# Hybrid DeltaNet and RG-LRU layer on 8 cores: equal shares for the delta-rule units, a new order of own-token tiles, and work moved from VectorE to ScalarE

## The chip, the cores and the metric

The kernel runs on the 8 cores of one Trainium2 chip, in one launch. Each core has a matrix engine (TensorE, PE; its weight loads are PEld), a VectorE (DVE), a ScalarE (ACT), a GpSimd (POOL), a sync engine (SP) that issues most DMAs, and 16 DMA engines. Every core computes 64 of the 512 output tokens. The cores exchange nothing. The metric is the device time in microseconds of the slowest core, as a median over runs; lower is better.

## The reference

One layer, 512 tokens, model width 2048, float32:

```
h = rms_norm(x); proj = h @ w_in          # q k v z a b | xb yb | two merge gates
q,k,v = silu(conv4(qkv)); q,k = l2norm    # 8 heads of 128
g = -exp(A_log)*softplus(a+dt_bias); beta = sigmoid(b)
per head and chunk, g summed over the chunk:
  decay[i,j] = exp(g_i - g_j) for j <= i, else 0
  lower = strict_lower((k*beta) k^T * decay);  T = inverse(I + lower)
  u = T (v*beta);  w = T (k*beta*exp(g))
  v_new = u - w S;  o = (q*exp(g)) S + (q k^T * decay) v_new
  S = S*exp(g_last) + (k*exp(g_last-g))^T v_new
o_gdn = rms_norm(o) * silu(z)
RG-LRU: xc = conv4(xb)+b; r,i = sigmoid(block-diagonal(xc)); a = exp(-8 r softplus(-lam))
  h_t = a h_{t-1} + sqrt(1-a^2) i xc;  o_lru = h * gelu(yb)
x = x + (sig(gate1)*(o_gdn @ w_bg) + sig(gate2)*(o_lru @ w_bl)) @ w_out
x = x + relu(rms_norm(x) @ w_up)^2 @ w_down;  out = rms_norm(x)
```

## The kernel before, in words

Each core sees its own 64 tokens last in a window of 512, the tokens ahead of its own in front and zeros before them. The k, v and LRU inputs are needed for all 512 tokens ("wide" tiles: 128 output columns by 512 tokens, named k0-k7, v0-v7, x0-x7); everything else only for the 64 own tokens ("own" tiles of 512 columns: y, z, q, g, then l and d for the two branch projections, o, u and w for output projection and MLP).

All weights come in one stream, `w_stream`, of 480 pieces of 128 x 1024 numbers, 0.524 MB each. A piece is two halves of 512. Ahead of use, ScalarE copies it to `w_hi` in a reduced type (`split`, L963) and VectorE writes the rest `w_lo` (L1228); the split of piece n + 3 is issued as piece n starts (`LOOK`), into 4 buffers. A wide half is 12 matmuls of 512 columns (L735), in two ticks of six; an own half is two (L752).

Raw pieces land in a ring of 8 buffers (`w_raw`). Once the last wide tile, x7 (piece 150), has been multiplied, the memory of `act_hi` and `act_lo` becomes 14 further buffers (`w_more`); from piece 158 on, pieces are loaded in groups of two. A slot is refilled when its piece has been split.

The order is a plan made on the host (`build_schedule`). `SEGMENTS` lists wide and own tiles that are interleaved. The plan walks through "ticks" with estimated costs and hangs jobs of the other engines on them; every engine walks the same plan in order, so a job that waits holds up what is behind it on that engine, splits included. The jobs:

- `conv`: for each k and v tile, `xpad_t` from the bank (L1320), four taps into `y_t` (L1235, L1237), a SiLU, for k the L2 norm, and a store to `kv_scratch`. `CONV_AT` holds the offsets of its stages.
- `decay`: projection and functions for g and beta, on 16 partitions.
- `lru`: the recurrence of one x tile, stages 0 to 9. Stages 4 and 5 are two matmuls in one bank (L905, L909). The last stage (L1409) gives `lru_ready`.
- `invert` and `apply`: the delta rule in 8 units (two groups of four heads by four chunks of 128), stages 0 to 12 and 0 to 4. The inverse starts from the exact inverse of the 2x2 diagonal blocks and doubles the block five times. Each doubling is a group of matmuls (L761), `prod_e` on VectorE (L1462), another group, a subtraction (L1472) and a transpose (L1473). "Step 7.3" below is invert stage 3 of unit 7.
- `fold`: turns the result of an own tile, which holds two partial sums for each token, into 64 tokens (L922).
- `gated` 0 builds `lru_s` for the l tiles once all recurrences are done; on SP the same job waits for `lru_ready` and loads x1. `gated` 1 builds `o_s` for the d tiles.

Units start at ticks that follow the segments; a unit's steps are spread evenly over its own window:

```
starts = [tick_of[begin] + 2 for begin, _ in spans[1:]] + [first_tick[of_name["l", 2]], merge - 4]
while cum[starts[0]] < cum[tick_of[spans[0][1]]] + 9.0:
    starts[0] += 1
```

Of the kernel before, what the change touches and what calls it, by code (L numbers as in the profile page):

```python
# [30 lines left out]
P = 128  # L31
# [68 lines left out]

# [8 lines left out]

CONV_AT = {"k": (0, 0.8, 1.8, 3.0, 4.6, 6.0, 7.4, 9.8, 11.5, 13.0, 14.5), "v": (0, 0.8, 1.8, 3.0, 4.6, 6.0, 7.4)}  # L110
LRU_AT = (0, 0.8, 1.8, 3.0, 6.2, 7.4, 8.6, 9.8, 10.8, 12.0)
# [30 lines left out]
def build_schedule():  # L142
# [88 lines left out]
    for m, (kind, index, _, _, last) in enumerate(tiles):  # L231
        end = end_tick[last]
        if m == 0:
            put("norm", 0, end, (0, 6.0))
        if (kind, index) == ("v", 0):
            put("decay", 0, end, (6.0, 8.0, 17.0, 19.0, 22.0, 28.0, 34.0))
        if kind in "kv":
            conv_read = put("conv", m, max(end, conv_read), CONV_AT[kind])[5]
        elif kind == "x":

            assert index == 0 or end >= lru_end, (index, end, lru_end)

            hurry = 0.45 if index == HEADS - 1 else 1.0
            lru_end = put("lru", m, end, [hurry * at for at in LRU_AT])[-1]
        else:
            put("fold", m, end, FOLD_AT if end < merge else FOLD_AT_LATE)
            if kind == "q":
                put("qnorm", index, end, (5.0, 6.5, 8.5, 10.0))
        if kind in "ow" and index == DB - 1:
            put("norm", 1 + "ow".index(kind), end, (3.6, 4.5))  # L250

    cost = [cum[0]] + [later - before for before, later in zip(cum, cum[1:])]
    starts = [tick_of[begin] + 2 for begin, _ in spans[1:]] + [first_tick[of_name["l", 2]], merge - 4]
    while cum[starts[0]] < cum[tick_of[spans[0][1]]] + 9.0:

        starts[0] += 1
    for u, (begin, end) in enumerate(zip(starts, starts[1:])):
# [61 lines left out]
def build_program(nc, x_t, w_stream, w_ab_in, ab_par_in, par_in, conv_par_in, token_mask_in, lru_w_a, lru_w_x, out):  # L319
    ctx = ExitStack()  # L320
    with ctx:
# [3 lines left out]
        def sem(name):  # L325
            return ctx.enter_context(nc.semaphore(name))
# [183 lines left out]
        def updates_before(u):  # L510
            return u - u // CHUNKS
# [127 lines left out]
        def _(pool):  # L639
# [14 lines left out]
                                    base=-NB, pattern=[[-1, NB]], channel_multiplier=1).then_inc(const_ready, 1)  # L654
            chain.then(nc.gpsimd.memset(causal[:, :], 1.0))
            chain.then(nc.gpsimd.memset(pairs[:, :], 0.0))
            later = pairs[:, :].rearrange("p (b h) -> p b h", h=2)[:, :, 1]
            chain.then(nc.gpsimd.affine_select(out=later, in_=later, compare_op=ALU.not_equal, fill=1.0, base=0,
                                               pattern=[[-2, P // 2]], channel_multiplier=1))
            chain.then(nc.gpsimd.memset(level[:, :, :], 1.0))  # L660
            for n, s in enumerate(LEVELS):
# [287 lines left out]
        def _(act):  # L949
# [272 lines left out]
        def _(dve):  # L1222
# [89 lines left out]
            def conv(m, s):  # L1312
# [4 lines left out]
                if s == 0:  # L1317
# [93 lines left out]
            def invert(u, s):  # L1411
                g, c, last = unit_of(u)
                xts, sc = xts_of[u % 2], sc_of[:, u % 2]
                if s == 0:
# [17 lines left out]
                    chain.then(tt(decay[:, :, :], g_bc[:, :, :], per_head(sc[:, 1, :]), ALU.subtract))  # L1432
                    ts(decay[:, :, :], decay[:, :, :], 0.0, None, ALU.min).then_inc(diff_ready, 1)
                elif s == 1:
                    dve.wait_ge(exp_ready, 2 * (u + 1) + lasts_before(u) + int(last))
                    chain.then(stt(out=sc[:, 7, :], in0=sc[:, 6, :], scalar=-2.0, in1=sc[:, 4, :], op0=ALU.mult, op1=ALU.mult))
                    if last:
# [10 lines left out]
                elif s == 2:  # L1448
# [18 lines left out]
                elif s >= 4 and s % 2 == 0:  # L1467
# [9 lines left out]
                if s == 6:  # L1477

                    dve.wait_ge(vt_done, u + 1)
                    if u:  # L1480
                        dve.wait_ge(xr_done, u)
                    tt(rhs[:, :, :], bank4(B_XT), per_head(sc[:, 6, :]), ALU.mult).then_inc(vt_used, 1)
                elif s == 10:
                    dve.wait_ge(kt_done, u + 1)
                    if last:
                        tt(attn[:, :, :], attn[:, :, :], bank4(B_XT, TO), ALU.mult).then_inc(kt_used, 1)
                    else:
                        if u:

                            dve.wait_ge(state_done, updates_before(u))  # L1490
                        tt(kd[:, :, :], bank4(B_XT), per_head(sc[:, 3, :]), ALU.mult).then_inc(kt_used, 1)
                    if c == 0:
# [213 lines left out]
```

## Time and profile before

| | before |
|---|---|
| median of 3 runs | 1165.84 us (1164.23 to 1166.12) |
| profiled execution | 1170.48 us, span of its slowest core (core 1) 1168.5 us |
| spans of the cores | 1154.8 to 1168.5 us |
| busy, share of the span | PE 87%, PEld 66%, DVE 77%, ACT 59%, POOL 1% |
| DMA | 271.96 MB, mean 233 GB/s |

The profiled execution's time is a little longer than its span, which runs from the first to the last instruction of a core. Busy shares are means over stages with different limits, so the table alone doesn't say what bounds the kernel.

### The profile page before, as it was taken

Reading aid. Unit: us, or ns where it says so; the run is one execution under the profiler, and the core shown is the slowest. Engines: PE = TensorE matmul, PEld = TensorE weight load, DVE = VectorE, ACT = ScalarE, POOL = GpSimd, SP = SyncE. Lnnn points to the kernel's source line nnn. Section 1 sums busy time; section 2 is a strip of 40 time slices with the busy share of each in tenths; the row PEclk is TensorE's granted clock in tenths of the full one; section 3 lists DMA queues with packets and bytes.
Section 4 is the critical chain, followed back from the end, with each engine's and each line's share of the span. In section 5 each row is a group of like instructions: output and inputs, shape, how many; then the busy total and the mean of one; then the engine's idle time right before and its main releaser. Section 6 shows DMA issues by size and latency. Waiting matters only on the chain.

```text
span 1168.5 us, 13141 instructions; the slowest of 8 cores (1154.8 to 1168.5 us)
## 1 busy us (share of the span) xinstructions
PE 1019.0 (87%) x4744; PEld 770.6 (66%) x4744; DVE 896.6 (77%) x1142; ACT 692.8 (59%) x842; POOL 16.1 (1%) x46
## 2 busy tenths in 40 slices
PE   4999899989999989889898698999978878777777
PEld 3776688877877778777776586576656555444455
DVE  4874878677687779878866668999877877777776
ACT  4763534443434366565535557889877776666664
POOL 2000000000000000000000000000000000000000
PEclk9999989989899899999978798999998998999998
DMA  9632758284737448675725797999999999999994
GB/s 262 192 113 65 219 164 224 84 198 116 218 100 209 134 126 217 172 213 157 182 78 151 238 341 249 334 343 339 336 341 333 339 340 333 337 341 338 335 336 165
DMA packets 70224, 271.96 MB, mean 233 GB/s; under 512 B 8688, under 2 KB 27248, under 8 KB 49168
## 3 DMA queue, kind: packets, MB, share of 16 engines
q1 hardware_dynamic: 68816, 266.86, 74.0%
q0 software_dynamic: 1344, 4.26, 0.9%
q8 instruction: 38, 0.62, 0.2%
q14 instruction: 26, 0.21, 0.1%
HBM read 266.31 MB, written 4.78 MB: 232 GB/s over the span
## 4 chain that ended last, share of the span: by engine, by line
PE 34%; DMA 29%; DVE 22%; ACT 8%; issue 6%; SPq 1%; DVEq 0%; ACTq 0%
DMA w_more<-w_stream_in 16%; PE ps L735 14%; DMA w_raw<-w_stream_in 14%; DVE w_lo L1228 9%; PE ps L752 7%; PE ps L761 6%; ACT w_hi L963 4%; DVE y_t L1237 2%; PE ps L922 2%; PE ps L755 1%; PE ps L848 1%; DVE s_t L1407 1%; SPq L591 0%; PE ps L892 0%; PE ps L909 0%
## 5 line engine op out<-in xcount | busy, mean ns | idle before, releaser
L1228 DVE TENSOR_TENSOR w_lo<-w_raw,w_hi 128x1024 fp32r<-128x1024 f32 x270 | 324.2, 1222 | 117.0 <-ACT w_hi L963 114.8
L963 ACT ACTIVATE w_hi<-w_raw 128x1024 fp32r<-128x1024 f32 x270 | 277.4, 1052 | 183.7 <-PE ps L752 71.9
L1228 DVE TENSOR_TENSOR w_lo<-w_more,w_hi 128x1024 fp32r<-128x1024 f32 x210 | 248.8, 1221 | 57.0 <-ACT w_hi L963 56.3
L963 ACT ACTIVATE w_hi<-w_more 128x1024 fp32r<-128x1024 f32 x210 | 214.4, 1054 | 72.7 <-DMA w_more<-w_stream_in 53.3
L735 PE MATMUL ps<-act_hi,w_hi 128*128 128x512 f32 x384 | 170.0, 443 | 17.9 <-DVE w_lo L1228 14.3
L735 PE MATMUL ps<-act_hi,w_lo 128*128 128x512 f32 x384 | 158.8, 414 | 0.0
L735 PE MATMUL ps<-act_lo,w_hi 128*128 128x512 f32 x384 | 158.7, 413 | 0.0
L752 PE MATMUL ps<-w_hi,u_s 128*128 128x512 f32 x256 | 115.2, 450 | 37.9 <-DVE w_lo L1228 37.7
L752 PE MATMUL ps<-w_hi,own_s 128*128 128x512 f32 x288 | 128.2, 445 | 11.3 <-DVE w_lo L1228 9.3
L752 PE MATMUL ps<-w_hi,h_s 128*128 128x512 f32 x256 | 112.7, 440 | 14.2 <-DVE w_lo L1228 14.1
L752 PE MATMUL ps<-w_lo,own_s 128*128 128x512 f32 x288 | 117.8, 409 | 0.0
L752 PEld LDWEIGHTS ps<-w_hi,u_s 128*128 128x128 f32 x256 | 49.6, 194 | 86.2 <-DVE w_lo L1228 78.9
L752 PE MATMUL ps<-w_lo,u_s 128*128 128x512 f32 x256 | 103.5, 404 | 0.0
L752 PE MATMUL ps<-w_lo,h_s 128*128 128x512 f32 x256 | 103.4, 404 | 0.0
L735 PEld LDWEIGHTS ps<-act_hi,w_hi 128*128 128x128 f32 x384 | 77.1, 201 | 38.0 <-issue 15.6
L735 PEld LDWEIGHTS ps<-act_lo,w_hi 128*128 128x128 f32 x384 | 77.0, 200 | 18.0 <-issue 2.9
L735 PEld LDWEIGHTS ps<-act_hi,w_lo 128*128 128x128 f32 x384 | 76.3, 199 | 18.7
L752 PEld LDWEIGHTS ps<-w_hi,h_s 128*128 128x128 f32 x256 | 50.0, 195 | 49.8 <-DVE w_lo L1228 41.6
L752 PEld LDWEIGHTS ps<-w_hi,own_s 128*128 128x128 f32 x288 | 57.0, 198 | 36.3 <-DVE w_lo L1228 21.1
L922 PE MATMUL ps<-fold,own_sum 128*128 128x64 f32 x368 | 54.5, 293 | 15.8 <-ACT own_sum L1126 10.5
L922 PEld LDWEIGHTS ps<-fold,own_sum 128*128 128x128 f32 x368 | 50.5, 206 | 25.5 <-ACT own_sum L1126 15.3
L752 PEld LDWEIGHTS ps<-w_lo,own_s 128*128 128x128 f32 x288 | 57.0, 198 | 14.5 <-issue 1.4
(273 smaller groups left out, 1236.8 us busy)
## 6 DMA issues: line engine op xcount, KB each, us to landing
w_more<-w_stream_in SPq DMA_DIRECT2D x105, 1024.0 KB, 9.3
w_raw<-w_stream_in SPq DMA_DIRECT2D x158, 512.0 KB, 7.2
w_raw<-w_stream_in SPq DMA_DIRECT2D x56, 1024.0 KB, 9.3
kv_scratch<-s_t POOLq DMA_DIRECT2D x16, 256.0 KB, 3.3
x_raw<-x_t_in SPq DMA_DIRECT2D x3, 1024.0 KB, 15.2
g_bc<-gb_scratch SPq DMA_DIRECT2D x8, 256.0 KB, 7.8
b_bc<-gb_scratch SPq DMA_DIRECT2D x8, 256.0 KB, 11.4
ks<-kv_scratch SPq DMA_DIRECT2D x8, 256.0 KB, 3.1
```

Of the source, the lines that this page charges most:

```text
L735: mm = nc.tensor.matmul(ps[:, bank, :], wt[:, n % SPLIT, w], a[:, k, :], start=first and kk == 0 and i == 0, stop=last and kk == WIDE_K - ...
L752: mm = nc.tensor.matmul(ps[:, bank, :], a[:, k0, :, :].rearrange("p s t -> p (s t)"), w, start=first and i == 0, stop=last and i == 1)
L755: mm = nc.tensor.matmul(ps[0:2 * NB, B_N, :], bef_s[:, k0, :, :].rearrange("p s t -> p (s t)"), w, start=first and i == 0, stop=last and i ...
L761: mm = nc.tensor.matmul(out4[:, h, :], lhs[:, h, :], rhs[:, h], start=True, stop=True)
L848: mm = nc.tensor.matmul(ps[0:2 * HEADS, B_N, :], wt[:, w], a[:, k, :], start=k == 0 and j == 0, stop=k == KT - 1 and j == 2)
L922: mm = nc.tensor.matmul(ps[:, bank, f * width + n0:(f + 1) * width], own_sum[:, i % 2, f * P:(f + 1) * P], fold[:, :], start=True, stop=True)
L963: run(w_hi[:, n % SPLIT, :], raw(n), ACT.Copy).then_inc(w_hi_ready, 1)
L1228: tt(w_lo[:, n % SPLIT, :], raw(n), w_hi[:, n % SPLIT, :].bitcast(F32), ALU.subtract)\
L1237: tap = stt(out=y, in0=padded[:, at + j:at + j + n], scalar=weight(j), in1=y if j else bias, op0=ALU.mult, op1=ALU.add)
L1407: chain.then(nc.vector.tensor_tensor_scan(tla[:, :], decayed, thi[:, :], 0.0, ALU.mult, ALU.add))
```

## The change

Five edits.

1. The units get equal shares of the time (by the plan's cost estimates) from 9 after the end of the first segment to 9 before the merge.
2. The own tiles are ordered anew. y0 and y1 move from the first segment to the second, which leaves the first with wide tiles alone; z0, q0, z1 and q1 go one each to v4 to v7; g4 to g6 with x0 and x1.
3. The causal mask moves into the exponent. It holds 0 or -1000 and is applied by a minimum in front of the exponential, where it was a product behind it.
4. The first inverse writes only the odd columns on VectorE (half width); ScalarE copies the even columns from the identity.
5. ScalarE takes the first tap of each k and v convolution, and the scaled copies of the transposed v and k (`rhs`, `kd`), each in four instructions of 128x128. The other taps of a conv come 0.4 to 1.0 later in the plan.

```diff
 SEGMENTS = [
-    ("k0 k1 k2 k3 v0 v1 v2 v3", "y0 y1"),
-    ("k4 k5 k6 k7", "z0"),
-    ("v4", "z1 q0-"),
-    ("v5 v6", "-q0 g4"),
-    ("v7 x0", "q1 g5-"),
-    ("x1 x2", "-g5 g6 g7"),
-    ("x3 x4", "g0 g1"),
-    ("x5 x6 x7", "g2"),
+    ("k0 k1 k2 k3 v0 v1 v2 v3", ""),
+    ("k4 k5 k6 k7", "y0 y1"),
+    ("v4", "z0"),
+    ("v5", "q0"),
+    ("v6", "z1"),
+    ("v7", "q1"),
+    ("x0 x1", "g4 g5 g6"),
+    ("x2 x3", "g7 g0-"),
+    ("x4 x5", "-g0 g1"),
+    ("x6 x7", "g2"),
     ("", "g3 l0 l1 l2 l3"),
 ]
+UNITS_END = 9.0
...
-CONV_AT = {"k": (0, 0.8, 1.8, 3.0, ...), "v": (0, 0.8, 1.8, 3.0, ...)}
+CONV_AT = {"k": (0, 1.8, 2.6, 3.4, ...), "v": (0, 1.8, 2.6, 3.4, ...)}
...
-            put("decay", 0, end, (6.0, 8.0, 17.0, 19.0, 22.0, 28.0, 34.0))
+            put("decay", 0, end, (8.5, 10.0, 17.0, 19.0, 22.0, 28.0, 34.0))
...
-    starts = [tick_of[begin] + 2 for begin, _ in spans[1:]] + [first_tick[of_name["l", 2]], merge - 4]
-    while cum[starts[0]] < cum[tick_of[spans[0][1]]] + 9.0:
-        starts[0] += 1
+    first_at, last_at = cum[tick_of[spans[0][1]]] + 9.0, cum[merge - 4] - UNITS_END
+    starts = [next(at for at in range(len(cum)) if cum[at] >= first_at + u * (last_at - first_at) / UNITS)
+              for u in range(UNITS + 1)] + [merge - 4]
...
 # ScalarE, conv
+                if s == 0:
+                    act.wait_ge(bank_free[bank], uses + 1)
+                    run(y_t[:, :], xpad_t[0][:, 0:T], ACT.Copy, scale=conv_par[:, first:first + 1]).then_inc(tap_ready, 1)
 # ScalarE, invert
+                elif s == 1:
+                    run(odd_of(xts_of[u % 2][:, :, :], 0), half_heads(odd(ident[:, :], 0)), ACT.Copy)\
+                        .then_inc(xts_even_ready, 1)
+                elif s == 6:
+                    act.wait_ge(vt_done, u + 1)
+                    for h in range(GH):
+                        inst = run(rhs[:, h, :], bank4(B_XT)[:, h, :], ACT.Copy, scale=sc[:, 6, h:h + 1])
+                    inst.then_inc(vt_used, 1)
+                elif s == 10 and not last:
+                    act.wait_ge(kt_done, u + 1)
+                    for h in range(GH):
+                        inst = run(kd[:, h, :], bank4(B_XT)[:, h, :], ACT.Copy, scale=sc[:, 3, h:h + 1])
+                    inst.then_inc(kt_used, 1)
 # VectorE, conv
+                if s == 1:
+                    dve.wait_ge(tap_ready, i + 1)
-                if s < CONV:
+                if 1 <= s < CONV:
 # VectorE, invert
-                    ts(decay[:, :, :], decay[:, :, :], 0.0, None, ALU.min).then_inc(diff_ready, 1)
+                    tt(decay[:, :, :], decay[:, :, :], all_heads(causal[:, :]), ALU.min).then_inc(diff_ready, 1)
...
-                    chain.then(tt(decay[:, :, :], decay[:, :, :], all_heads(causal[:, :]), ALU.mult))
...
-                    chain.then(tt(xts[:, :, :], lt[:, :, :], all_heads(pairs[:, :]), ALU.mult))
-                    chain.then(tt(xts[:, :, :], all_heads(ident[:, :]), xts[:, :, :], ALU.subtract))
+                    chain.then(tt(xts_odd, odd_of(lt[:, :, :]), half_heads(odd(pairs[:, :])), ALU.mult))
+                    chain.then(tt(xts_odd, xts_odd, half_heads(odd(ident[:, :])), ALU.add))
+                    dve.wait_ge(xts_even_ready, u + 1)
...
-                    tt(rhs[:, :, :], bank4(B_XT), per_head(sc[:, 6, :]), ALU.mult).then_inc(vt_used, 1)
...
-                        tt(kd[:, :, :], bank4(B_XT), per_head(sc[:, 3, :]), ALU.mult).then_inc(kt_used, 1)
```

## Rows read from the trace of the kernel before

**Rows 1.** Spans and mean granted clock by core.

```profile
core 1: 1168.5 us, clock 0.946
```

**Rows 2.** Windows, core 1; the first row names the columns.

```profile
core 1: us, PE busy (x) PEld busy (x) DVE busy (x) ACT busy (x) POOL busy (x), PEclk, DMA share, GB/s
...
144.00:158.00 14.00, 12.03 (x43) 9.59 (x44) 13.16 (x23) 2.80 (x4) 1.57 (x3) 0.64 0.49 141
158.00:616.00 458.00, 430.49 (x2266) 353.02 (x2265) 347.89 (x534) 216.78 (x268) 4.88 (x9) 0.95 0.59 161
...
626.00:660.00 34.00, 23.14 (x110) 17.64 (x108) 26.50 (x41) 17.82 (x24) 0.00 (x0) 0.79 0.73 232
660.00:708.00 48.00, 39.29 (x238) 33.60 (x238) 35.35 (x49) 27.05 (x34) 0.00 (x0) 0.89 0.88 278
708.00:740.00 32.00, 29.03 (x125) 21.94 (x126) 28.89 (x35) 22.61 (x28) 0.00 (x0) 0.91 0.97 308
740.00:1140.00 400.00, 333.11 (x1293) 218.40 (x1293) 327.61 (x304) 303.14 (x352) 0.00 (x0) 0.97 1.00 338
```

**Rows 3.** Chain that ended last: start us, us, what.

```profile
622.93 2.80 PE ps L735 x12
...
625.73 1.80 PE ps L761 x16
...
707.63 7.39 DMA w_raw<-w_stream_in
...
1141.65 10.40 DMA w_more<-w_stream_in
```

**Rows 4.** Timeline, SP queue: start, us, instruction.

```profile
628.62 18.38 SPq L552 DMA_DIRECT2D w_more<-w_stream_in  x7
...
658.66 0.66 SPq L631 DMA_DIRECT2D x<-x_t_in  x1
```

**Rows 5.** Timeline, VectorE: start, us, instruction, [idle before].

```profile
136.57 3.34 DVE L1247 RECIPROCAL ab<-ab 16x512 f32<-16x512 f32 x1
...
631.12 0.69 DVE L1390 TENSOR_TENSOR xpad_t<-ps,rstd 128x512 f32<-128x512 f32 x1
...
640.89 0.43 DVE L1433 TENSOR_SCALAR decay<-decay 128x512 f32<-128x512 f32 x1
...
647.62 1.23 DVE L1228 TENSOR_TENSOR w_lo<-w_more,w_hi 128x1024 fp32r<-128x1024 f32 x1 [6.30 <-ACT w_hi L963]
```

**Rows 6.** Timeline, matrix engine: rows with a wait ahead of them.

```profile
145.97 0.79 PE L752 MATMUL ps<-w_hi,own_s 128*128 128x512 f32 x1 [5.43 <-DVE w_lo L1228]
...
191.65 1.05 PE L884 MATMUL ps<-ones,th_t 128*128 128x1 f32 x8 [1.10 <-ACT th_t L1019]
...
608.29 1.97 PE L761 MATMUL ps<-prod_e,xts 128*128 128x64 f32 x8 [2.83 <-DVE prod_e L1462]
```

**Rows 7.** Instructions by form, 0 to 710 us: count | busy us, mean ns | idle.

```profile
L1228 DVE TENSOR_TENSOR w_lo<-w_raw,w_hi 128x1024 fp32r<-128x1024 f32 x166 | 201.2, 1221 | 90.1 <-ACT w_hi L963 88.6
...
L963 ACT ACTIVATE w_hi<-w_raw 128x1024 fp32r<-128x1024 f32 x166 | 171.8, 1052 | 152.1 <-PE ps L752 70.9 <-PE ps L735 33.0 <-PE ps L755 25.6
...
L1098 ACT ACTIVATE vnew<-ps 128x512 f32<-128x512 f32 x8 | 4.7, 582 | 1.8 <-PE ps L761 1.7
...
L1235 DVE TENSOR_SCALAR y_t<-xpad_t,conv_par 128x512 f32<-128x512 f32 x16 | 7.8, 487 | 0.6
...
L1454 DVE TENSOR_TENSOR xts<-lt,pairs 128x512 f32<-128x512 f32 x8 | 5.5, 692 | 0.3
...
L1482 DVE TENSOR_TENSOR rhs<-ps,sc 128x512 f32<-128x512 f32 x8 | 5.2, 653 | 0.0
...
L1044 ACT ACTIVATE y_t<-token_mask,par 128x512 f32<-128x512 f32 x8 | 5.8, 721 | 18.7 <-DVE s_t L1400 18.7
...
L1433 DVE TENSOR_SCALAR decay<-decay 128x512 f32<-128x512 f32 x8 | 3.4, 427 | 0.3
...
L1476 DVE TENSOR_TENSOR xts<-xts,ps 128x256 f32<-128x256 f32 x8 | 3.3, 416 | 0.2
...
L1139 ACT ACTIVATE zs<-ps 128x256 f32<-128x256 f32 x2 | 0.8, 384 | 3.6 <-PE ps L922 3.6
```

More of the change, by code:

```diff
@@ L70 @@
 CONV_PARS = CONV * 3 * HEADS
+MASKED = -1000.0
 HALF = 512
@@ L108 @@
 WIDE = "kvx"
-CONV_AT = {"k": (0, 0.8, 1.8, 3.0, 4.6, 6.0, 7.4, 9.8, 11.5, 13.0, 14.5), "v": (0, 0.8, 1.8, 3.0, 4.6, 6.0, 7.4)}
+CONV_AT = {"k": (0, 1.8, 2.6, 3.4, 4.6, 6.0, 7.4, 9.8, 11.5, 13.0, 14.5), "v": (0, 1.8, 2.6, 3.4, 4.6, 6.0, 7.4)}
 LRU_AT = (0, 0.8, 1.8, 3.0, 6.2, 7.4, 8.6, 9.8, 10.8, 12.0)
@@ L440, in build_program @@
         kk_done, vt_done, kt_done, ks_done = sem("kk_done"), sem("vt_done"), sem("kt_done"), sem("ks_done")
+        xts_even_ready, tap_ready = sem("xts_even_ready"), sem("tap_ready")
         lt_ready, last_cleared, last_ready, xs_ready = sem("lt_ready"), sem("last_cleared"), sem("last_ready"), sem("xs_ready")
@@ L494, in blocks, with odd, odd_of, half_heads @@
             return slice(index * FB, (index + 1) * FB)
+        def odd(mask, at=1):
+            return mask.rearrange("p (b two) -> p b two", two=2)[:, :, at]
+        def odd_of(tile3d, at=1):
+            return tile3d.rearrange("p h (b two) -> p h b two", two=2)[:, :, :, at]
+        def half_heads(mask):
+            return mask.unsqueeze(1).to_broadcast([P, GH, P // 2])
         def half_of(tile3d, n, odd=0):
@@ L654, in _ @@
                                     base=-NB, pattern=[[-1, NB]], channel_multiplier=1).then_inc(const_ready, 1)
-            chain.then(nc.gpsimd.memset(causal[:, :], 1.0))
+            chain.then(nc.gpsimd.memset(causal[:, :], 0.0))
             chain.then(nc.gpsimd.memset(pairs[:, :], 0.0))
-            later = pairs[:, :].rearrange("p (b h) -> p b h", h=2)[:, :, 1]
-            chain.then(nc.gpsimd.affine_select(out=later, in_=later, compare_op=ALU.not_equal, fill=1.0, base=0,
+            later = odd(pairs[:, :])
+            chain.then(nc.gpsimd.affine_select(out=later, in_=later, compare_op=ALU.not_equal, fill=-1.0, base=0,
                                                pattern=[[-2, P // 2]], channel_multiplier=1))
@@ L669, in _ @@
                     pattern=[[2 * s, P // (2 * s)], [0, s]], channel_multiplier=-1))
-            nc.gpsimd.affine_select(out=causal[:, :], in_=causal[:, :], compare_op=ALU.is_ge, fill=0.0,
+            nc.gpsimd.affine_select(out=causal[:, :], in_=causal[:, :], compare_op=ALU.is_ge, fill=MASKED,
                                     base=0, pattern=[[1, P]], channel_multiplier=-1).then_inc(masks_ready, 1)
@@ L1008, in conv @@
                 i = CONV_TILES.index(m)
+                kind, head, bank, uses, _ = TILES[m]
+                if s == 0:
+                    first = "qkv".index(kind) * HEADS + head
+                    act.wait_ge(bank_free[bank], uses + 1)
+                    if i == 0:
+                        act.wait_ge(conv_par_loaded, 16)
+                    else:
+                        act.wait_ge(s_ready, i)
+                    run(y_t[:, :], xpad_t[0][:, 0:T], ACT.Copy, scale=conv_par[:, first:first + 1]).then_inc(tap_ready, 1)
                 if s == 4:
@@ L1084, in invert @@
                         run(e_g[:, :, 0:TO], g_bc[:, :, P - TO:P], ACT.Exp).then_inc(exp_ready, 1)
+                elif s == 1:
+                    if u >= 2:
+                        act.wait_ge(vnew_done, u - 1)
+                    else:
+                        act.wait_ge(const_ready, 4)
+                    run(odd_of(xts_of[u % 2][:, :, :], 0), half_heads(odd(ident[:, :], 0)), ACT.Copy)\
+                        .then_inc(xts_even_ready, 1)
+                elif s == 6:
+                    act.wait_ge(vt_done, u + 1)
+                    if u:
+                        act.wait_ge(xr_done, u)
+                    for h in range(GH):
[3 more added lines that the diff above has]
+                    act.wait_ge(kt_done, u + 1)
+                    if u:
+                        act.wait_ge(state_done, updates_before(u))
+                    for h in range(GH):
+                        inst = run(kd[:, h, :], bank4(B_XT)[:, h, :], ACT.Copy, scale=sc[:, 3, h:h + 1])
+                    inst.then_inc(kt_used, 1)
                 elif s == 3:
@@ L1453, in invert @@
                     dve.wait_ge(lt_ready, u + 1)
-                    chain.then(tt(xts[:, :, :], lt[:, :, :], all_heads(pairs[:, :]), ALU.mult))
-                    chain.then(tt(xts[:, :, :], all_heads(ident[:, :]), xts[:, :, :], ALU.subtract))
+                    xts_odd = odd_of(xts[:, :, :])
+                    if u >= 2:
+                        dve.wait_ge(vnew_done, u - 1)
+                    chain.then(tt(xts_odd, odd_of(lt[:, :, :]), half_heads(odd(pairs[:, :])), ALU.mult))
+                    chain.then(tt(xts_odd, xts_odd, half_heads(odd(ident[:, :])), ALU.add))
+                    dve.wait_ge(xts_even_ready, u + 1)
                     nc.vector.transpose(flat(xs), flat(xts)).then_inc(xs_ready, 1)
@@ L1476, in invert @@
                         tt(part, part, compact(bank4(B_XT, P // 2), n), ALU.subtract).then_inc(x_ready, 1)
[L1477 to L1481, printed above, removed]
[L1482 to L1484 removed]
+                if s == 10:
                     if last:
+                        dve.wait_ge(kt_done, u + 1)
                         tt(attn[:, :, :], attn[:, :, :], bank4(B_XT, TO), ALU.mult).then_inc(kt_used, 1)
[L1487 to L1491 removed]
                     if c == 0:
```

## The prediction, made before the change was run

> **What bounds the kernel now.** I read five views in this order. The cores' spans first: core 1 is the slowest at 1168.5 us [rows 1], and the argument is made on it. The windows then show two regimes [rows 2]. From 13 to 626 us the matrix engine does the wide tiles: it is busy 430 of 458 us in the longest stretch and the DMA share is 0.59, so the streams wait for compute. From 740 to 1140 us the DMA share is 1.00 at 338 GB/s: compute waits for weights. Between the two stand 114 us in which neither is full. The chain of waits says the same from the other end: its last long link is a weight group landing at 1152.05, and 16.5 us of closing work follow [rows 3].
>
> What is fixed is the hand-over. The last wide matmul ends at 625.7 [rows 3]; only then may the 14 extra buffers (w_more) be filled, the first being issued at 628.6 [rows 4]. 322 pieces of 0.524 MB are left, at 338 GB/s 499.5 us. So
>
> time = T (end of the wide tiles) + what follows it, now 1168.5 - 625.7 = 542.8.
>
> In the 114 us after T the queues moved 34 x 0.232 + 48 x 0.278 + 32 x 0.308 = 31.1 MB [rows 2], which at 338 GB/s takes 92: 22 us of the stream were lost, and the floor of the second part is 521. Where they went: the SP queue issues seven groups from 628.6 on, reaches the job `gated` and stands until lru_ready, when it loads x1 at 658.66 [rows 4]. And the vector engine, which must finish that recurrence, idles 6.3 us before 647.62, just after the exponent inputs of unit 7 at 640.89 [rows 5]: ScalarE waited for the start of unit 7, so its weight copies came late, and VectorE then waited for them. Later the o_s of unit 7 comes only when the matrix engine is already at `d`, and the ring of 22 pieces fills once more until the link that starts at 707.63 [rows 3].
>
> **The change, part by part.** From the two schedules I counted, for each stretch of pieces, instructions times the means of [rows 7]; a matmul of 512 columns costs 2.80 / 12 = 0.233 us, a group of eight in a unit 1.80 / 2 = 0.90 [rows 3].
>
> *Equal shares.* Unit 7 now starts at piece 141 instead of 154, unit 6 at 126 instead of 139. At T, steps 7.2 to 7.7 are done, where before 6.10 was the last. So 13.5 groups (6.11 two, 6.12, apply 6.0 to 6.3, 7.2 to 7.7 with the transpose) move ahead of T: +12.2 us on T. Behind T there is left for pieces 152 to 175: matrix engine 37 us (was 47), VectorE 42 (was 57), ScalarE 40 (was 42). Recurrence 7 starts at T, as recurrence 6 now ends before it, where it began 5.4 us late, at 631.12 [rows 5], and took 27.5 us from there to the load of x1. Without the 6.3 us idle, and with 7.8 to 7.10 (3 us of VectorE) beside it in place of 7.0 to 7.2 (7 us), it takes 17 to 18. The seven groups of w_more take 7 x 3.1 = 22 us to stream, so `gated` no longer starves the queue, or by 1 or 2 us. Afterwards the ring asks that split 175 is done by about T + 60; 42 us of vector work at the 1.3 by which such stretches run over their work gives 55. I take 3 of the 22 us as lost still (filling the queue, x1 itself): **-19**. Bounds: -22 if nothing is lost, -8 if the ring fills again as at 700 to 708.
>
> *Reordered own-token tiles.* The first stretch is wide tiles alone, y0 and y1 come with k4 to k7. The count of own tiles ahead of x7 is the same, so no matmul is added. The decay job, 8 us of VectorE from 136.57 without a split between [rows 5], now falls at pieces 11 to 15, four wide ticks (5.6 us) each, where a split may be 14 us late. Before it stood where pieces are short: the matrix engine waited 5.43 us at 145.97 [rows 6] and the clock of 144 to 158 was 0.64, another 0.36 x 14 = 5.0 [rows 2]. That goes: **-10.4** (bounds 0 and -10.4). Against it, g4 to g6 with x0 and x1 make the densest stretch, pieces 80 to 107: VectorE 74 us (28 splits x 1.22, 1.3 recurrences, the steps of 1.2 units, the taps of q1 and the end of v7) to the matrix engine's 68. Before, the densest stretch had 66 to 61. Over all stretches VectorE exceeds by 10.4 instead of 5.0: **+5.4** (bounds 0 and +10). Recurrence steps 4 and 5 fall in one tick for x2, x3, x4 and x7 instead of x4 and x7, and the second then waits for ScalarE: **+2** (0 to +5).
>
> *Less VectorE work.* Per unit: the min against the mask 0.43 to 0.69, one product less (-0.69), two of 0.69 to half width (0.42, nearest row L1476; bounds 0.35 and 0.69), rhs off (-0.65): -1.6 x 8. kd off, 6 x 0.65; sixteen first taps off, 16 x 0.49. In all -25 us, where VectorE is busy 348 of 458 in the longest stretch [rows 2]. It is not the bound, so it counts only where the matrix engine waits for a late VectorE result. Between 158 and 616 the engine idles 27.5 us, 25.9 of it in 14 waits of 0.9 to 3.5, of which the first and the last are shown; six, like the last, wait for prod_e [rows 2, 6], and the clock of 0.95 costs 23 more. Of these 50 I take a quarter, as a quarter of the waits' cause moves away: **-12** (bounds 0 and -25).
>
> *ScalarE's new work.* Taps 16 x 0.72; even copies 8 x 0.38; rhs and kd 14 x 4 copies of 128x128, a form no row shows. From 0.582 at 512 columns and 0.384 at 256, 128 columns give 0.285; the 256-column row is the upper bound, and I take 0.33. In all 33 us, on an engine busy 217 of 458 [rows 2]: hidden by that idle time, **0**. The cover fails where ScalarE stands in front of a weight copy: the tap waits for VectorE's xpad_t, the rhs copies for the transpose, and the copy of piece n + 3 is queued behind, then VectorE's w_lo, then the matrix engine. Bounds 0 and +35.
>
> The row of the old tap (0.49) against ScalarE's 0.72 for as many elements says that ScalarE is the dearer place [rows 7]. The Trainium skill, ScalarE: Activation LUTs, "Rules for kernel authors", says the same of products: keep them on VectorE. By its "What ACT_TABLE_LOAD costs" a copy with a pointer scale takes 279 + 0.833 x 128 = 386 ns, overlapping 93, so four are 1.27 us and the 14 sets 17.8, an estimate from that page. The sum stays 0 by it, as the rule prices the engine and not the wait.
>
> PE-side sum on T: +12.2 - 10.4 + 5.4 + 2 - 12 = -2.8, T about 623. With -19 behind it: -21.8. The profiled execution took 1170.48 us for a span of 1168.5; the median of the runs is 1165.84, 4.6 below it, and the same shift is kept. 1165.84 - 21.8 = **1144.0 us**.
>
> **Rivals.**
> 1. *The hand-over improves, the wide part does not.* The waits at prod_e return at other places, the dense stretch costs +10 and nothing of the 50 us goes: T + 12.2 - 10.4 + 10 + 2 = +14; with -19, 1161. For it: a wait arises wherever a unit step shares a tick with another job, and there are as many steps. Against: 25 us less on VectorE. Chance 0.17.
> 2. *The hand-over is lost again.* T at -3 but only -8 behind: 1155. It needs the recurrence to take over 28 us or unit 7's apply steps to stall. For it: each apply step crosses PE and ScalarE, and the clock was 0.79 and 0.89 here. Chance 0.13.
> 3. *The wide part smooths out.* Half of the 50 us goes and the dense stretch hides: T -10; with -21, 1135. Chance 0.17.
> 4. *Slower: ScalarE's queue.* The 38 new stops (16 taps, 8 even copies, 14 scaled sets) each hold back the next weight copy. In a run of own pieces the split of n + 3 has 3 x 0.93 us, of which 1.05 and 1.22 are the two halves of it: 0.5 us of slack. If each stop costs the matrix engine its 1.3 us less that slack and a matching share of lowered clock, 1.0, that is +38 and the time 1182. It decides from 0.6 us a stop on. Against it: in wide stretches the slack is over 10 us, and ScalarE idles half the time. Chance 0.08.
> 5. *No effect*, the gains and a part of rival 4 cancelling within 0.2%: 0.04.
>
> Forecast 0.41. The range from 1131 (rival 3 with both its bounds) to 1161 (rival 1) leaves out rivals 4, 5 and the ends of others, about 0.2. A change within 0.2% (2.3 us) is about what a measurement of this kernel can't tell from none. Faster 0.88, same 0.04, slower 0.08.
>
> **What would show it.** T, the end of the last wide matmul, at 612 to 633, and 520 to 526 us from there to the end. w_more issued at T with no stand of SP near T + 20; lru_ready at T + 18 to 24. DMA share near 1.00 from T + 5 on. No wait over 2 us at pieces 20 to 30. VectorE 25 us less busy, ScalarE 33 more. Idle of w_lo for w_hi (the copies late) not larger. I am wrong if T lies beyond 640, or if the stretch behind T still takes over 535.

## The result, and the profile after: 1168.7 us, slower by 0.3%

The changed kernel takes 1168.7 us (median of 14 runs), the kernel before, on the same chips, 1165.7 (14 runs). The ratio is 1.003 [1.0021, 1.0039]: 0.3% slower, where 1144.0 us and a gain were forecast, and outside the range. (Executions in which one die ran at a visibly lower clock are left out of all ratios, and the means over the cores leave out two cores each in the profiles of e7, e9 and e13 (cores 6 and 7) and e10 (cores 0 and 1), whose granted clock up to the end of the wide tiles was 0.88 to 0.90 where the others had 0.92 or more.) The profiled execution took 1168.43 us; its slowest core is core 2.

First the cores, then the windows of core 2 with stretches that answer to those of [rows 2], moved with the end of the wide tiles.

```profile
core 2: 1166.4 us, clock 0.953
```

```profile
core 2: us, PE busy (x) PEld busy (x) DVE busy (x) ACT busy (x) POOL busy (x), PEclk, DMA share, GB/s
144.00:158.00 14.00, 9.14 (x34) 6.97 (x33) 10.28 (x19) 6.12 (x9) 1.13 (x2) 0.88 0.53 94
158.00:631.00 473.00, 436.12 (x2360) 358.14 (x2359) 349.55 (x543) 249.55 (x355) 4.34 (x8) 0.96 0.64 168
641.00:675.00 34.00, 27.30 (x127) 21.14 (x127) 27.68 (x37) 20.63 (x24) 0.00 (x0) 0.85 0.91 281
675.00:700.00 25.00, 22.08 (x121) 17.74 (x120) 19.33 (x20) 19.63 (x26) 0.00 (x0) 0.96 1.00 342
...
740.00:1130.00 390.00, 324.41 (x1250) 214.84 (x1248) 316.02 (x293) 291.64 (x339) 0.00 (x0) 0.96 1.00 340
```

The DMA share is 0.91 in the first 34 us behind the wide tiles (it was 0.73), then 1.00 (0.88): the hand-over improved. But it starts later. The matrix engine's last wide matmul, and SP's timeline, which answers to [rows 4]:

```profile
641.75 0.40 PE L749 MATMUL ps<-act_hi,w_lo 128*128 128x512 f32 x1
```

```profile
642.21 15.60 SPq L566 DMA_DIRECT2D w_more<-w_stream_in  x7
665.54 0.67 SPq L645 DMA_DIRECT2D x<-x_t_in  x1
```

w_more is issued 13.6 us later than before on the slowest cores, x1 only 23.3 behind it, where it was 30.0. Over all eight cores, one profiled execution each:

| mean of 8 cores, us | before | after |
|---|---|---|
| T, end of the last wide matmul | 622.6 | 640.9 |
| from T to the end | 540.6 | 521.6 |
| D, start of the first d piece (176) | 705.0 | 701.0 |
| span | 1163.1 | 1162.5 |

Behind T 19.0 us were won, as much as forecast. T itself rose by 18.3 instead of falling by 2.8, and took it all back. These means end even; that the timed slowest core is 0.3% slower is finer than two single profiles show.

Where T went shows on three engines. First the matrix engine's waits in the stretch where it had stood 5.43 us for the decay job [rows 6]:

```profile
151.97 0.80 PE L749 MATMUL ps<-act_hi,w_hi 128*128 128x512 f32 x1 [4.86 <-DVE w_lo L1275]
165.19 1.98 PE L775 MATMUL ps<-ks 128*128 128x128 f32 x8 [4.12 <-DMA vs<-kv_scratch]
```

Then ScalarE and VectorE just before the first of them:

```profile
142.97 0.63 ACT L1034 ACTIVATE th_t<-y_t 128x512 f32<-128x512 f32 x1 [11.59 <-DVE y_t L1284]
...
148.92 0.72 ACT L1031 ACTIVATE y_t<-xpad_t,conv_par 128x512 f32<-128x512 f32 x1 [4.37 <-DVE xpad_t L1367]
149.54 1.04 ACT L977 ACTIVATE w_hi<-w_raw 128x1024 fp32r<-128x1024 f32 x1
```

```profile
132.48 3.34 DVE L1294 RECIPROCAL ab<-ab 16x512 f32<-16x512 f32 x1
...
146.33 0.17 DVE L1292 TENSOR_SCALAR lam<-lam 128x8 f32<-128x8 f32 x1
...
148.19 0.69 DVE L1367 TENSOR_TENSOR xpad_t<-ps,rstd 128x512 f32<-128x512 f32 x1
150.69 1.23 DVE L1275 TENSOR_TENSOR w_lo<-w_raw,w_hi 128x1024 fp32r<-128x1024 f32 x1 [1.80 <-ACT w_hi L977]
```

Read it in order of time. The decay job has VectorE from 131.3 to 140.7, with the reciprocal in it, and ScalarE stands 11.59 us behind it, for the y_t of a conv. So VectorE is late, and works through small instructions on `lam` before it comes to xpad_t. ScalarE has its new tap (L1031) at the head of its queue and stands 4.37 us for that xpad_t. Only then comes the weight copy, then w_lo, which VectorE in turn had to wait for, and the matrix engine has lost 4.86 us. ScalarE stood still in front of work that it could have done. This wait is there on all eight cores, 4.4 to 4.9 us at piece 19. It has two causes: the decay job, which has moved and has not become harmless, and the tap, which passes VectorE's lateness on to the weight copies. In e4 below, without the tap, no wait over 2 us stands here. The Trainium skill, PSUM — Partial Sum Buffer, "Engine vs sequencer instructions", says that ScalarE's, VectorE's and GpSimd's queues are strictly first in, first out; the order of these rows agrees.

The groups by form, core 2, 0 to 710 us, which answer to [rows 7] (count | busy us, mean ns | idle before them, and what ended it):

```profile
L1275 DVE TENSOR_TENSOR w_lo<-w_raw,w_hi 128x1024 fp32r<-128x1024 f32 x166 | 201.0, 1221 | 119.7 <-ACT w_hi L977 118.1
L1031 ACT ACTIVATE y_t<-xpad_t,conv_par 128x512 f32<-128x512 f32 x16 | 11.6, 723 | 56.8 <-DVE xpad_t L1367 56.8
L1122 ACT ACTIVATE rhs<-ps,sc 128x128 f32<-128x128 f32 x32 | 9.1, 365 | 2.8 <-PE ps L807 2.8
L1130 ACT ACTIVATE kd<-ps,sc 128x128 f32<-128x128 f32 x24 | 6.8, 365 | 0.8 <-PE ps L817 0.8
L1114 ACT ACTIVATE xts<-ident 128x256 f32<-128x256 f32 x8 | 3.4, 429 | 0.2
L1505 DVE TENSOR_TENSOR xts<-lt,pairs 128x256 f32<-128x256 f32 x8 | 3.4, 427 | 0.3
```

The work was priced well: 11.6 + 9.1 + 6.8 + 3.4 = 30.9 us on ScalarE where 33 were forecast. (Neighbouring rows overlap, as 148.92 + 0.72 and 149.54 do: in the means of the cores ScalarE as a whole was busy 25.5 us more, and VectorE 24.4 less.) Each scaled copy of 128x128 took 0.365 us, where 0.33 was taken. By the Trainium skill (ScalarE: Activation LUTs, "What ACT_TABLE_LOAD costs") the estimate was 0.386; the row lies between the two. What was not priced is the last column. Sixteen taps were busy 11.6 us and cost ScalarE 56.8 us of standing still, while the 56 scaled copies cost 3.6. And VectorE's idle for late copies rose from 88.6 us [rows 7] to 118.1.

### The profile page after: what moved, and what is told of

Same layout as the page of the kernel before. It is cut to its first block, busy times and chain, and to the rows that moved or that the text cites. A ratio compares the mean times of both kernels' runs of the same rounds, so it can differ in the third digit from the quotient of the medians.

```text
span 1166.4 us, 13211 instructions; the slowest of 8 cores (1157.5 to 1166.4 us)
## 1 busy us (share of the span) xinstructions
PE 1013.5 (87%) x4744; PEld 766.9 (66%) x4744; DVE 872.6 (75%) x1104; ACT 718.3 (62%) x922; POOL 16.1 (1%) x46
## 4 chain that ended last, share of the span: by engine, by line
DMA 37%; PE 29%; DVE 19%; ACT 7%; issue 6%; SPq 1%; DVEq 0%; ACTq 0%
DMA w_more<-w_stream_in 21%; DMA w_raw<-w_stream_in 15%; PE ps L749 11%; DVE w_lo L1275 8%; PE ps L766 6%; PE ps L775 5%; ACT w_hi L977 4%; DVE y_t L1284 2%; PE ps L936 2%; PE ps L769 1%; PE ps L862 1%; DVE s_t L1456 1%; PE ps L923 1%; PE ps L898 1%; ACT L1098 1%
## 5 line engine op out<-in xcount | busy, mean ns | idle before, releaser
L749 PE MATMUL ps<-act_hi,w_hi 128*128 128x512 f32 x384 | 164.4, 428 | 22.0 <-DVE w_lo L1275 19.8
L749 PE MATMUL ps<-act_lo,w_hi 128*128 128x512 f32 x384 | 155.5, 405 | 0.0
L749 PE MATMUL ps<-act_hi,w_lo 128*128 128x512 f32 x384 | 155.4, 405 | 0.0
L766 PE MATMUL ps<-w_lo,h_s 128*128 128x512 f32 x256 | 105.9, 414 | 0.0
L749 PEld LDWEIGHTS ps<-act_hi,w_lo 128*128 128x128 f32 x384 | 74.6, 194 | 18.3
L936 PEld LDWEIGHTS ps<-fold,own_sum 128*128 128x128 f32 x368 | 51.2, 211 | 36.9 <-ACT own_sum L1173 25.5
L766 PEld LDWEIGHTS ps<-w_hi,own_s 128*128 128x128 f32 x288 | 56.8, 197 | 25.0 <-DVE w_lo L1275 12.3
```

What stands on the lines that cost most here:

```text
L749: mm = nc.tensor.matmul(ps[:, bank, :], wt[:, n % SPLIT, w], a[:, k, :], start=first and kk == 0 and i == 0, stop=last and kk == WIDE_K - ...
L766: mm = nc.tensor.matmul(ps[:, bank, :], a[:, k0, :, :].rearrange("p s t -> p (s t)"), w, start=first and i == 0, stop=last and i == 1)
L936: mm = nc.tensor.matmul(ps[:, bank, f * width + n0:(f + 1) * width], own_sum[:, i % 2, f * P:(f + 1) * P], fold[:, :], start=True, stop=True)
```

## The experiments

Fifteen kernels, each timed in five rounds beside the kernel before. T and D are means over the cores, as above (over six cores in e7, e9, e10 and e13). The kernels ran on different chips, so times are compared by the ratio to the kernel before on the same chip.

| kernel | ratio to before | T | D | T to end |
|---|---|---|---|---|
| before | 1 | 622.6 | 705.0 | 540.6 |
| changed | 1.0030 [1.0021, 1.0039] | 640.9 | 701.0 | 521.6 |
| e1 shares | 0.9974 [0.9961, 0.9988] | 634.4 | 697.8 | 527.6 |
| e2 order | 1.0067 [1.0038, 1.0096] | 631.0 | 712.5 | 539.1 |
| e3 engines | 1.0056 [1.0035, 1.0077] | 628.0 | 710.9 | 541.5 |
| e7 no taps | 0.9968 [0.9944, 0.9991] | 614.5 | 696.8 | 539.6 |
| e8 no scaled copies | 1.0059 [1.0029, 1.0090] | 628.0 | 710.2 | 540.9 |
| e13 late tap | 0.9952 [0.9931, 0.9972] | 614.9 | 697.7 | 539.7 |
| e6 old unit places | 1.0141 [1.0118, 1.0165] | 640.1 | 720.6 | 540.2 |
| e9 thin dense | 1.0034 [1.0013, 1.0056] | 640.4 | 699.8 | 522.4 |
| e10 | 0.9945 [0.9933, 0.9958] | 628.7 | 693.7 | 526.4 |
| e14 early order | 0.9979 [0.9969, 0.9989] | 632.3 | 696.5 | 526.9 |
| e15 late order | 1.0071 [1.0058, 1.0084] | 646.1 | 705.1 | 522.5 |
| e4 changed, no taps | 0.9933 [0.9918, 0.9948] | 630.5 | 690.8 | 521.4 |
| e16 changed, late tap | 0.9924 [0.9902, 0.9947] | 630.3 | 691.4 | 522.7 |
| e17 first unit later | 0.9891 [0.9867, 0.9915] | 624.9 | 686.4 | 522.4 |
| e18 last unit later too | 0.9831 [0.9808, 0.9854] | 618.9 | 684.6 | 523.7 |

**The three parts alone (e1, e2, e3).** e1 is the kernel before with the new `starts`.

```diff
-    starts = [tick_of[begin] + 2 for begin, _ in spans[1:]] + ...
+    starts = [next(at for at in range(len(cum)) if cum[at] >= first_at + u * (last_at - first_at) / UNITS)
```

> The kernel before with only the equal shares of the units. Theory A (the two ends are coupled: the work up to the first d tile is one sum, so what moves ahead of T, the end of the wide tiles, comes off behind it): T later by 10 to 14 us, 16 to 20 us less from T to the end, the time within 3 us of 1165.7. Rival B (the shares by themselves win, and another edit spoils it): T later by under 5 us, the time 1148 to 1158. Rival C (the shares are what costs): the time over 1170.

e2 is the kernel before with the new `SEGMENTS` and decay offsets, each unit starting at its old piece.

> The kernel before with only the new order of the own tiles and the later start of the decay job; the units begin at the same pieces as before. Theory A: no matmul is added, one stall of 5 us goes and others come, 1163 to 1169. Rival: the order is what costs T (a dense stretch at pieces 80 to 107, the first unit's inputs late), then T is later by 6 us or more and the time over 1171. Rival by the prediction: the decay stall goes for nothing, T earlier by 5 to 10.

e3 is the kernel before, to the tick, with all edits of the engines' code (mask, half inverse, ScalarE's taps and scaled copies).

> The kernel before, same plan to the tick, with only the engine edits (mask in the exponent, half-width first inverse, ScalarE taps and scaled copies). Theory A (the matrix engine waits for the length of a step's chain, not for VectorE's load): VectorE 25 us less busy, idle of the matrix engine up to the first d tile within 4 us of 59, the time 1162 to 1168. Rival D (ScalarE stands at taps and copies, the prediction's fourth rival): idle larger by 5 or more, the time over 1170. The prediction's own step: idle and clock loss smaller by 12, the time 1152 to 1158.

The shares gain 0.26%. In e1 T rises by 11.8, close to the 12.2 us of moved work, and 13.0 come back behind T, less than the 16 to 20 expected. The order costs 0.67% when the units stay where they were, with T 8.4 us later: the rival that named the order. The engine edits, which take 23 us of work off VectorE (mean of the cores), cost 0.56%, as rival D said.

**Which engine edit (e7, e8).** e7 is e3 with the first tap back on VectorE; e8 is e3 with `rhs` and `kd` back on VectorE.

```diff
 # e7, ScalarE and VectorE
-                    run(y_t[:, :], xpad_t[0][:, 0:T], ACT.Copy, scale=...).then_inc(tap_ready, 1)
-                    dve.wait_ge(tap_ready, i + 1)
-                if 1 <= s < CONV:
+                if s < CONV:
```

> As e3_engines (engine edits alone, plan of before), with the first taps back on VectorE; mask, half-width inverse and scaled copies on ScalarE stay. Theory E (the taps are what costs in the engine edits: ScalarE waits for xpad_t in front of the conv's chain and of the weight copies, and 4.5 of the 6.5 us lie in pieces 0 to 31): within 2.5 us of the kernel before, pieces 0 to 31 back at 151 us from 156. Rival F (the scaled copies cost): it stays over 1.004 of before.

> As e3_engines, with rhs and kd back on VectorE and the taps still on ScalarE. Theory E: no faster than e3_engines, ratio 1.004 to 1.007. Rival F: ratio under 1.002, and e7 is the slow one.

Without ScalarE's taps the loss of 0.56% is a gain of 0.32%, a little more than theory E allowed, and T falls by 13.5 us. Without the scaled copies nothing changes: T is 628.0 in both. Both edits move products from VectorE to ScalarE, and the scaled copies are the larger one (15.9 us of ScalarE time, the taps 11.6).

**The engine's time or its wait (e13).** e3, with ScalarE's tap at the conv's stage 1 instead of 0, when xpad_t is long written.

```diff
-                if s == 0:
+                if s == 1:
                     first = "qkv".index(kind) * HEADS + head
...
-                if s == 1:
+                if s == 2:
                     dve.wait_ge(tap_ready, i + 1)
-                if 1 <= s < CONV:
-                    tap = taps(..., col, (s,))
+                if 2 <= s < CONV:
+                    tap = taps(..., col, (1,) if s == 2 else (2, 3))
```

> The kernel of the old order with all engine edits (1.0056), where ScalarE's tap is asked for one stage later in the plan (after VectorE has long written xpad_t), VectorE's tap 1 with stage 2, its taps 2 and 3 with stage 3. ScalarE does the same work, but no longer stands waiting for xpad_t in front of a weight copy. Theory of the wait in the queue: 0.997 to 1.000, like the kernel without ScalarE taps (0.9968), and ScalarE's idle for xpad_t nearly gone. Rival, that it is the engine's time (0.72 us a tap in front of a copy): 1.003 to 1.006 still.

0.9952, better than the range of the theory: the whole cost is gone, with the same sixteen instructions on ScalarE. The groups of core 2 over the whole run, of e3:

```profile
L1030 ACT ACTIVATE y_t<-xpad_t,conv_par 128x512 f32<-128x512 f32 x16 | 11.6, 724 | 53.6 <-DVE xpad_t L1366 53.5
L1283 DVE SCALAR_TENSOR_TENSOR y_t<-xpad_t,conv_par,y_t 128x512 f32<-128x512 f32 x48 | 35.7, 745 | 3.7 <-ACT y_t L1030 2.6
L1274 DVE TENSOR_TENSOR w_lo<-w_raw,w_hi 128x1024 fp32r<-128x1024 f32 x270 | 324.0, 1221 | 145.0 <-ACT w_hi L976 143.6
```

of e13:

```profile
L1030 ACT ACTIVATE y_t<-xpad_t,conv_par 128x512 f32<-128x512 f32 x16 | 11.5, 720 | 17.9 <-DVE xpad_t L1366 17.7 <-ACT rs_t L1047 0.2
L1274 DVE TENSOR_TENSOR w_lo<-w_raw,w_hi 128x1024 fp32r<-128x1024 f32 x270 | 323.9, 1221 | 123.8 <-ACT w_hi L976 122.1
```

and of e7, which has no tap on ScalarE:

```profile
L1265 DVE TENSOR_TENSOR w_lo<-w_raw,w_hi 128x1024 fp32r<-128x1024 f32 x270 | 324.2, 1221 | 119.1 <-ACT w_hi L976 116.8
```

The tap is as long in e13 as in e3 (720 ns), but its wait for xpad_t falls from 53.5 to 17.7 us, and VectorE's wait for late copies from 143.6 to 122.1, nearly to the 116.8 of e7. VectorE's own wait for the tap was only 2.6 us in e3 (L1283), so it isn't that either. It is the wait at the head of ScalarE's queue, not the work.

**The same in the changed kernel (e4, e16).** e4 is the changed kernel without ScalarE's taps, e16 the changed kernel with them a stage later; the edits are those of e7 and e13.

> The changed kernel with the first tap of each k and v convolution back on VectorE; all else as changed. My theory, that ScalarE's tap is what turns the change from a gain into a loss (0.9% between the two kernels of the old order that differ in it): ratio to before 0.993 to 0.997, T 8 to 12 us earlier than in the changed kernel's 640.9 (mean over cores). Rival, that the new order's dense runs of pieces leave no cover for any of it and the taps count only in the old order: 1.001 to 1.004. Rival, that VectorE is the bound in the new order, so that 8 us more on it cost: 1.006 or more.

> The changed kernel, ScalarE's tap asked for one stage later (as in the late-tap kernel of the old order). Theory, that standing in front of weight copies for xpad_t is the whole cost of the taps in the changed kernel too: 0.993 to 0.995, like the changed kernel with its taps on VectorE (0.9933), idle of ScalarE for xpad_t from 57 us down to under 25. Rival, that in the new order's dense runs the 0.72 us of each tap counts: 0.998 to 1.003.

0.9933 and 0.9924, alike within their intervals, and T falls by 10.4 and 10.6 us. So this one wait, 1.0% or 11 us, is what makes the changed kernel slower than the one before. In e16 the taps' wait is 6.5 us, with the tap as long as ever:

```profile
L1031 ACT ACTIVATE y_t<-xpad_t,conv_par 128x512 f32<-128x512 f32 x16 | 11.4, 714 | 6.5 <-DVE xpad_t L1367 6.5
```

**What the order costs (e6, e9, e10, e14, e15).** e6 is the changed kernel with each unit at its piece of before. e9 moves g4 out of the densest stretch. e10 is the old order with equal shares and all engine edits but the taps; e14 and e15 give it the early and the late part of the new order.

```diff
 # e6
-    starts = [next(... equal shares ...)] + [merge - 4]
+    starts = [next(at for at, tick in enumerate(ticks) if tick[0] >= n)
+              for n in (35, 48, 63, 79, 95, 119, 139, 154, 168)] + [merge - 4]
 # e9
-    ("v6", "z1"), ("v7", "q1"), ("x0 x1", "g4 g5 g6"),
+    ("v6", "z1 g4-"), ("v7", "-g4 q1"), ("x0 x1", "g5 g6"),
 # e14, on e10
-    ("k0 k1 k2 k3 v0 v1 v2 v3", "y0 y1"), ("k4 k5 k6 k7", "z0"),
+    ("k0 k1 k2 k3 v0 v1 v2 v3", ""), ("k4 k5 k6 k7", "y0 y1 z0"),
-            put("decay", 0, end, (6.0, 8.0, ...
+            put("decay", 0, end, (8.5, 10.0, ...
 # e15, on e10: y0 y1 first, k4 to k7 alone, from v4 on as changed
```

> The changed kernel with the units starting at the pieces of before (35, 48, 63, 79, 95, 119, 139, 154), all else kept. Theory A: T earlier by 10 to 14 us, 10 to 20 us more from T to the end, the time 1165 to 1172. Rival (the larger unit load ahead of T is all that made T late and the stream could be kept full without it): T earlier by 12 and the time below 1160.

> The changed kernel with one own tile (g4) moved out of the stretch of x0 and x1 to v6 and v7, all else kept; g4, g5 and g6 there made 28 pieces with 74 us of VectorE and 68 of the matrix engine, which took 86. Theory G (the order's cost is this stretch): T earlier by 4 to 8, ratio to before 0.996 to 1.000 where the changed kernel is 1.003. Rival (the stretch is only where the lateness shows): ratio 1.002 to 1.005.

> The kernel before with equal shares, mask in the exponent, half-width inverse and scaled copies on ScalarE; no ScalarE taps, old order of tiles. Theory: the shares' 0.997 stays and the rest is neutral or better, ratio 0.992 to 0.998. Rival (every relief of VectorE is worth nothing or costs): 0.998 to 1.003.

> The best kernel so far (old order, equal shares, mask, half inverse, scaled copies on ScalarE, taps on VectorE: 0.9945) with only the early part of the new order: y0 and y1 with k4 to k7, first segment wide alone, decay at 8.5. If the early part is what the new order costs (0.7%): 0.999 to 1.003. If it is the late part (v4 to x7): 0.992 to 0.996, or lower by up to 0.5% if the decay stall is really saved.

> The best kernel so far (0.9945) with only the late part of the new order (v4 z0, v5 q0, v6 z1, v7 q1, x0 x1 g4 g5 g6, ...), y0 and y1 in the first segment and decay as before. If the late part is what the new order costs: 0.999 to 1.003, T 5 us or more later; if the early part: 0.993 to 0.996.

The new order with the old unit places costs 0.67% in e2 and, with the engine edits on top, 1.41% in e6. With equal shares and no taps on ScalarE it costs nothing: e4 (new order) 0.9933, e10 (old order) 0.9945. Thinning the densest stretch (e9) leaves the ratio at 1.0034 and T at 640.4, so that stretch is not the cost. The early part alone costs 0.34% and the late part alone 1.3%, both together nothing; neither expectation had this. Nor did any expectation have e6: to put the units back to their old places takes 12.2 us of work out of what lies ahead of T, but T falls by 0.8 only. The costs of the parts don't add up. What decides seems to be how each unit's steps fall between pieces; I haven't isolated that.

**The first and the last unit (e17, e18).** e17 is e4 with the first unit later by 5 of the plan's units, e18 is e17 with the last one later by 5 too.

```diff
-    first_at, last_at = cum[tick_of[spans[0][1]]] + 9.0, cum[merge - 4] - UNITS_END
+    first_at, last_at = cum[tick_of[spans[0][1]]] + 14.0, cum[merge - 4] - UNITS_END
 # e18 too
-UNITS_END = 9.0
+UNITS_END = 4.0
```

> The changed kernel with its taps on VectorE (0.9933), the first unit starting 14 instead of 9 behind the end of the first segment. Theory, that the decay stall was not saved but replaced by the first unit's wait for its k and v load (5.3 us at 157.95 on core 1) and the lower clock behind it: 0.988 to 0.991. Rival, that the wait moves to another place, or that the units squeezed by 5 give it back: 0.992 to 0.995.

> The last kernel with the units' end 5 later too (UNITS_END 4). If the end is set by the sum of work up to the first d tile, moving unit work across the end of the wide tiles changes T (2 to 5 us earlier) and not the time: within 0.2% of the last kernel. Rival, that T alone counts: 0.2 to 0.4% faster than it.

The first unit's first products (k with k) wait for k and v to come back from memory. The matrix engine, core 1, of e4:

```profile
157.95 2.08 PE L775 MATMUL ps<-ks 128*128 128x128 f32 x8 [5.28 <-DMA vs<-kv_scratch]
```

and of e17:

```profile
145.18 0.79 PE L749 MATMUL ps<-act_hi,w_hi 128*128 128x512 f32 x1 [2.92 <-DVE w_lo L1266]
166.71 1.11 PE L775 MATMUL ps<-decay,lt 128*128 128x64 f32 x8 [2.55 <-DVE decay L1497]
```

On this core the wait at ks is gone, and 2.92 and 2.55 us stand elsewhere. The mean over the cores falls from 4.7 to 2.1 us for ks, and rises from 0.0 to 1.4 at decay. e17 gains 0.4% on e4 (0.9891), though: 5.4 us of lost time went in the pieces 32 to 150 (next section), not at the first unit. So the gain was as forecast and its place was not, and the theory named in the expectation isn't shown.

e18 comes to 0.9831 and beats all others: 1149.3 us, 19 less than the kernel before beside it. Its windows and SP's issues, core 2:

```profile
622.00:656.00 34.00, 24.93 (x104) 18.84 (x102) 24.61 (x31) 20.52 (x27) 0.00 (x0) 0.77 0.88 276
656.00:700.00 44.00, 39.36 (x209) 32.90 (x209) 33.85 (x40) 28.93 (x36) 0.00 (x0) 0.91 1.00 344
```

```profile
621.05 17.44 SPq L566 DMA_DIRECT2D w_more<-w_stream_in  x7
645.35 0.67 SPq L645 DMA_DIRECT2D x<-x_t_in  x1
```

I had held T and what follows to be one sum and expected no change. That was too simple. T fell by 6.0 us: 28 matmuls of units, 3.1 us, moved behind T, and 2.9 us of waits went. The stretch behind T grew by only 1.3. The table shows what that stretch depends on. It is 539 to 542 us in every kernel with the old unit places, 526 to 528 with equal shares and the old late order, and 521 to 524 with equal shares and the new late order. Within each of the three groups T differs by up to 27 us and the stretch behind it by at most 2.4, so T counts in full in all of them, also where the stream behind it doesn't run full. Only work that crosses T trades one against the other.

## Why the prediction was wrong

The time that each stretch of pieces took beyond the matrix engine's own work in it (waits and lowered clock), means over the cores as above, worked out from the traces. The work is an estimate: the matmuls of the stretch times what one costs at full clock. With the median spacing of these matmuls in the trace in its place, the work in pieces 32 to 150 is 10 us more and the lost time as much less; differences between kernels move by under 2 us, and those within one order of tiles hardly at all.

| pieces | before | changed | e7 | e4 | e17 | e18 |
|---|---|---|---|---|---|---|
| 0 to 31 | 27.7 | 33.2 | 25.7 | 25.2 | 25.1 | 27.1 |
| 32 to 150 | 59.3 | 61.0 | 53.5 | 58.4 | 53.0 | 47.7 |
| 151 to 175 | 32.6 | 21.9 | 32.4 | 22.1 | 23.2 | 24.6 |

By the prediction's own terms:

- *What bounds the kernel; behind T -19.* Right in size: 540.6 to 521.6, and the DMA share rose as said. But it was put down to the equal shares alone, and they gave 13.0 (e1); the rest came only with the new late order (e15, 522.5). And the last recurrence was not done in 17 to 18 us: on core 2 x1 was loaded 23.4 us behind T, and SP stood 7.7 us for it. That cost little, as the groups already issued kept the DMA share at 0.99 from 646 to 666. So this term came out partly by luck.
- *Units moved ahead, +12.2 on T.* The count is right: 108 matmuls, 13.5 groups of eight, moved ahead of T. In the old order they cost T what was said (+11.8 in e1), in the new order with the taps only 0.8 (e6 to changed). The terms of the sum are not independent.
- *ScalarE's new work, 0, "hidden by that idle time".* This is the step that failed and gave the sign: a term put at nothing. The work was hidden: e13 and e16 have it all and lose nothing. The 16 taps' wait for xpad_t wasn't: +10.4 on T in the changed kernel (against e4), +13.5 in the old order (e3 against e7). Rival 4 named this mechanism and its queue in order. But it charged each of the 38 stops alike, where the 14 sets of scaled copies cost nothing (e8), and so the whole seemed unlikely. It also held wide stretches for safe, with over 10 us of slack; the wait at 151.97 stands ahead of a wide matmul. Measured in the changed kernel, a tap costs 10.4 / 16 = 0.65 us, near the 0.6 from which rival 4 was to decide, but only sixteen of the 38 stops do.
- *Less VectorE work, -12.* Over-sized: -8.1 (e7, T 622.6 to 614.5), with 15 us of work gone, as its taps are VectorE's again. In pieces 32 to 150, where 59.3 us had been lost, that gave 5.8 back. Which of its edits gave it isn't isolated; with the taps on ScalarE, the scaled copies gave nothing (e8). In e18, the same edits with the units and own tiles at other places, the loss is 11.6 less than before, so places matter at least as much as the amount of work.
- *Decay stall -10.4, dense stretch +5.4, recurrence +2.* Together -3.0 forecast, +3.8 measured (e4's T less e7's, less 12.2); between e10 and e4, both with equal shares, the order costs T 1.8. In the changed kernel the decay job came at pieces 15 and 16, not 11 to 15, and its stall of 5.43 us was replaced by the one of 4.4 to 4.9 us at piece 19, where no harm was expected. Without the taps (e4) this one is gone too, but pieces 0 to 31 lost 27.7 us before and 25.2 in e4: a new wait for the first unit's load, 3.5 to 6.9 us on the eight cores, stands at piece 21. This wait was not in the sum at all. The dense stretch alone is not shown to cost anything (e9).

12.2 + 10.4 - 8.1 + 3.8 = 18.3, T's whole rise; it must close, as the last term is what the others leave. T at 640.9 lies beyond the 640 from which the prediction called itself wrong, and three more of its signs failed: SP's stand up to T + 23, a wait over 2 us at piece 21 (on three cores), and w_lo's idle for w_hi, which rose. e4, the change without its one bad wait, lies 0.7% below before, still 14 us above the forecast: 3.9 from the VectorE term and 6.8 from the order, and some 3 us not resolved. Rival 1 (T +14, -19 behind, 1161) came nearest to what e4 is.

## What to carry to other kernels

Before an instruction moves to an engine with spare time, look not at its length but at what it waits for, and at what stands behind it in the queue: the same tap cost 1.0% asked for at once and nothing asked for one stage later, and its row in the profile told them apart only by the idle column. A stall that is moved away should be followed to the next input that is late. And ask of a change ahead of a hand-over whether it removes time or moves work across: here what was removed ahead of T counted nearly in full, and only what crossed came back behind.

## What the runs showed that was not expected

Shifting the units by a few microseconds in the plan, with every instruction kept, moved the time by 0.4% and 0.6% (e17, e18), as much as all edits of the engines' code together (0.56%). Nor did a lower clock behind the wide tiles cost much there: over the first 34 us the granted clock of core 2 was 0.77 in e18 and 0.85 in the changed kernel, at DMA shares of 0.88 and 0.91, and T to the end differs by 2.1 us in the means, against the 22.0 us by which T differs.
